# Halving whole rows instead of strided reductions, and softmax sums inverted on ScalarE ahead of the value product, in a hybrid mLSTM and differential-attention step on eight cores

## What was changed

The reductions over the 8 key tiles (`mx`, `s_t_sum`, `p_m_sum`) become three additions or maxima of halves: 4 tiles with 4, 2 with 2, 1 with 1. The buffer for that of attention shares its place with `xo`, whose load moves from the key projections to just ahead of the first `wo` chunk and waits for the last `s_t_sum`. On TensorE the sum's product (`dsum`) goes ahead of the value product (`dval`). VectorE's `diff_sum` goes ahead of the sample sequence's work. The reciprocal of the sums leaves VectorE; ScalarE takes exp(-ln(sum)) in place of its copy.

```diff
--- before.py
+++ after.py
@@ -155,7 +155,9 @@
     cst = sb("cst", [P, NCST])
     vec = sb("vec", [P, NVEC])
     row = sb("row", [H, NROW - R_SEL])
+    xo_at = -(-nc.sbuf_base // 32) * 32
     xo = sb("xo", [P, KT, OWN])
+    halves_d = nc.alloc_sbuf_tensor_at("halves_d", [P, NKT // 2, 2 * NQ], F32, offset=xo_at)
     ho = sb("ho", [P, KT, OWN])
     ada_row = sb("ada_row", [P, 2, P])
     ones = sb("ones", [P, P])
@@ -260,6 +262,7 @@
     den = at_region(late, "den", [P, OWN])
     rstd_m = at_region(late, "rstd_m", [P, 2, 2 * OWN])
     rstd_d = at_region(late, "rstd_d", [P, 2, 2 * OWN])
+    halves_m = at_region(late, "halves_m", [P, NKT // 2, NQ])
 
     late = [reg_v_at, reg_v_end]
     both = at_region(late, "both", [P, 2, OWN])
@@ -350,6 +353,8 @@
                     sp.dma_start(wif[:], d_wif).then_inc(wif_loaded, 16)
                 if name == ("kv", 1):
                     sp.dma_start(cst[:], d_cst).then_inc(cst_loaded, 16)
+                if name == ("wo", 0):
+                    sp.wait_ge(*V.after("s_t_sum", H - 1))
                     sp.dma_start(xo[:], d_xo).then_inc(xo_loaded, 16)
                 if c >= SLOTS:
                     old = CHUNKS[c - SLOTS]
@@ -713,6 +718,11 @@
                 mm.then_inc(*T.step("dall", h))
 
             def diff_values(h):
+                product("dsum", h)
+                pe.wait_ge(*V.after("s_t_sum", h))
+                if reused("dsum", h):
+                    pe.wait_ge(*freed("dsum", h))
+                pe.matmul(bank("dsum", h)[:, 0:2 * NQ], ones[:], s_t_sum[:], start=True, stop=True).then_inc(*T.step("dsum", h))
                 pe.wait_ge(*A.after("p_d", h))
                 product("dval", h)
                 if reused("dval", h):
@@ -722,11 +732,6 @@
                     mm = pe.matmul(out[:, 0:2 * NQ], v_d[:, t, h, :], s_t[:, t, :, :].rearrange("p m q -> p (m q)"),
                                    start=(t == 0), stop=(t == NKT - 1))
                 mm.then_inc(*T.step("dval", h))
-                product("dsum", h)
-                pe.wait_ge(*V.after("s_t_sum", h))
-                if reused("dsum", h):
-                    pe.wait_ge(*freed("dsum", h))
-                pe.matmul(bank("dsum", h)[:, 0:2 * NQ], ones[:], s_t_sum[:], start=True, stop=True).then_inc(*T.step("dsum", h))
 
             def sample_keys():
                 pe.wait_ge(k_gathered, 16 * NPG)
@@ -1150,7 +1155,9 @@
                 out = bank("dsum", h)
                 if h:
                     act.wait_ge(*V.after("dval", h - 1))
-                act.activation(sum_d[:].rearrange("p m q -> p (m q)"), out[:, 0:2 * NQ], ACT.Copy).then_inc(*A.step("dsum", h))
+                act.activation(sum_d[:].rearrange("p m q -> p (m q)"), out[:, 0:2 * NQ], ACT.Ln).then_inc(*A.step("dsum_ln", h))
+                act.wait_ge(*A.after("dsum_ln", h))
+                act.activation(sum_d[:], sum_d[:], ACT.Exp, scale=-1.0).then_inc(*A.step("dsum", h))
                 if h == H - 2:
                     sample_sum()
             for i in range(2):
@@ -1381,7 +1388,11 @@
                     dve.tensor_tensor(p_m[:, t0:t1, :], out[:, 0:(t1 - t0) * NQ].rearrange("p (t q) -> p t q", q=NQ), dec_w[:, t0:t1, :], ALU.mult).then_inc(*V.step("ms", h, i))
                 V.also("p_m", h)
                 dve.wait_ge(*V.after("p_m", h))
-                dve.tensor_reduce(p_m_sum[:], p_m[:].rearrange("p t q -> p q t"), AX_X, ALU.add).then_inc(*V.step("p_m_sum", h))
+                dve.tensor_tensor(halves_m[:], p_m[:, 0:4, :], p_m[:, 4:8, :], ALU.add).then_inc(*V.step("p_m_4", h))
+                dve.wait_ge(*V.after("p_m_4", h))
+                dve.tensor_tensor(halves_m[:, 0:2, :], halves_m[:, 0:2, :], halves_m[:, 2:4, :], ALU.add).then_inc(*V.step("p_m_2", h))
+                dve.wait_ge(*V.after("p_m_2", h))
+                dve.tensor_tensor(p_m_sum[:], halves_m[:, 0, :], halves_m[:, 1, :], ALU.add).then_inc(*V.step("p_m_sum", h))
 
             def mlstm_out(h):
                 if h:
@@ -1406,6 +1417,14 @@
                     out = bank("tk", h, i)
                     dve.tensor_tensor(wk[:, 4 * i:4 * i + 4, :], out.rearrange("p (t n) -> p t n", t=4), w_col[:, 4 * i:4 * i + 4, h].unsqueeze(2).broadcast_to((P, 4, DH)), ALU.mult).then_inc(*V.step("tk", h, i))
 
+            def halve(dst, op, name, h):
+                s = s_t[:].rearrange("p t m q -> p t (m q)")
+                dve.tensor_tensor(halves_d[:], s[:, 0:4, :], s[:, 4:8, :], op).then_inc(*V.step(name + "_4", h))
+                dve.wait_ge(*V.after(name + "_4", h))
+                dve.tensor_tensor(halves_d[:, 0:2, :], halves_d[:, 0:2, :], halves_d[:, 2:4, :], op).then_inc(*V.step(name + "_2", h))
+                dve.wait_ge(*V.after(name + "_2", h))
+                dve.tensor_tensor(dst, halves_d[:, 0, :], halves_d[:, 1, :], op).then_inc(*V.step(name, h))
+
             def diff_logits(h):
                 if h:
                     dve.wait_ge(*T.after("dval", h - 1))
@@ -1418,7 +1437,7 @@
                     dve.scalar_tensor_tensor(out=s_t[:, t0:t1, m, :], in0=out[:, 0:(t1 - t0) * NQ].rearrange("p (t q) -> p t q", q=NQ), scalar=DQK ** -0.5, in1=mask[:, t0:t1, :], op0=ALU.mult, op1=ALU.add).then_inc(*V.step("ds", h, m, i))
                 dve.wait_ge(*V.after("ds", h, 1, i))
                 dve.wait_ge(*A.after("ds", h, 1, i - 1))
-                dve.tensor_reduce(mx[:], s_t[:].rearrange("p t m q -> p m q t"), AX_X, ALU.max).then_inc(*V.step("mx", h))
+                halve(mx[:].rearrange("p m q -> p (m q)"), ALU.max, "mx", h)
 
             def diff_diag(h):
                 dve.wait_ge(*T.after("dmax", h))
@@ -1442,14 +1461,12 @@
                 dve.wait_ge(*A.after("p_d", h))
                 if h:
                     dve.wait_ge(*T.after("dsum", h - 1))
-                dve.tensor_reduce(s_t_sum[:], s_t[:].rearrange("p t m q -> p (m q) t"), AX_X, ALU.add).then_inc(*V.step("s_t_sum", h))
+                halve(s_t_sum[:], ALU.add, "s_t_sum", h)
 
             def diff_out(h):
                 dve.wait_ge(*A.after("dsum", h))
-                dve.reciprocal(sum_d[:], sum_d[:]).then_inc(*V.step("sum_inv", h))
                 dve.wait_ge(*T.after("dval", h))
                 out = bank("dval", h)
-                dve.wait_ge(*V.after("sum_inv", h))
                 dve.tensor_tensor(o_d[:].rearrange("p m q -> p (m q)"), out[:, 0:2 * NQ], sum_d[:].rearrange("p m q -> p (m q)"), ALU.mult).then_inc(*V.step("dval", h))
                 dve.wait_ge(*V.after("dval", h))
                 dve.scalar_tensor_tensor(out=hd[:, h, Q0:OWN], in0=o_d[:, 1, :], scalar=neg_lam, in1=o_d[:, 0, :], op0=ALU.mult, op1=ALU.add).then_inc(*V.step("o_sum", h))
@@ -1525,9 +1542,9 @@
                 key_weights(h)
                 diff_shift(h)
                 mlstm_out(h)
+                diff_sum(h)
                 (lambda: None, sample_logits, sample_shift, lambda: None)[h]()
                 (lambda: None, sample_diag, lambda: None, lambda: [sample_state(i) for i in range(H)])[h]()
-                diff_sum(h)
                 diff_out(h)
 
             def branch(name, src, r):
```

## What the kernel has to compute

```python
def diff_attend(q1, q2, k1, k2, v, mask, lam):
    s1 = jnp.where(mask, jnp.einsum('bqhd,bkhd->bhqk', q1, k1) * DQK_D ** -0.5, -jnp.inf)
    s2 = jnp.where(mask, jnp.einsum('bqhd,bkhd->bhqk', q2, k2) * DQK_D ** -0.5, -jnp.inf)
    a = jax.nn.softmax(s1, axis=-1) - lam * jax.nn.softmax(s2, axis=-1)
    return jnp.einsum('bhqk,bkhv->bqhv', a, v)
...
    # mLSTM, one head
    num = jnp.einsum('btsh,bshv->bthv', s, vb) + ...
    den = jnp.sum(s, axis=2) + ...
    h = num / jnp.maximum(jnp.abs(den), jnp.exp(-m_t))[..., None]
```

## Where the time went without the edit

| what | value |
|---|---|
| time, median of 3 (lowest to highest) | 600.99 us (599.97 to 601.49) |
| span of the profiled execution, slowest core (core 0) | 583.1 us |
| spans of the 8 cores | 575.3 to 583.1 us |
| busy in the span: TensorE, VectorE, ScalarE | 93%, 53%, 27% |
| head loop, about 278 to 398 us; TensorE busy in 290:400 | 103.5 of 110 us |
| granted TensorE clock in 320:330, 360:370, 370:380 (1.00 in most other slices of the loop) | 0.71, 0.84, 0.65 |
| a 32-matmul `fill` projection in the loop, most / those in the low stretches | 3.67 to 3.88 us / 5.53 and 6.84 us |
| exponential of `s_t` on ScalarE, mean of one | 1,938 ns |
| reciprocal of `sum_d` on VectorE, mean of one | 1,778 ns |
| reduction `p_m_sum` on VectorE, mean of one | 2,047 ns |
| ScalarE: Copy of `sum_d`; Ln and Exp of a 268-column norm | 388 ns; 475 and 426 ns |
| ScalarE table loads in 278:425 | 3, beside the two Sigmoids and the Ln of `rstd_d` between them |

### Its profile

One profiled execution on the slowest core, in us unless ns is written; L12 is line 12 of the kernel. 1 busy time (PEld: TensorE's weight loads), 2 busy tenths in 40 slices (PEclk: granted clock), 3 DMA queues, 4 the chain that ended last, 5 costly groups with the idle time before them and its releaser, 6 DMA issues.

```text
span 583.1 us, 11327 instructions; the slowest of 8 cores (575.3 to 583.1 us)
## 1 busy us (share of the span) xinstructions
PE 540.6 (93%) x4240; PEld 521.9 (90%) x4240; DVE 311.9 (53%) x692; ACT 158.2 (27%) x402; POOL 22.9 (4%) x23
## 2 busy tenths in 40 slices
PE   1669999999999999999999989999998999999994
PEld 0458899999999999999889888998997999999994
DVE  1379669377775567721879487565404444443003
ACT  3556641121111122015251324124325311111002
POOL 0043200000000000004000000000000000000000
PEclk9968999999999999998999899699997999999998
DMA  8969710405160642629621122023679888888871
GB/s 232 314 223 332 245 46 28 145 2 173 45 217 17 202 133 85 210 84 298 207 74 73 72 74 74 6 101 123 210 251 328 294 289 289 289 289 289 289 249 38
DMA packets 15188, 101.10 MB, mean 173 GB/s; under 512 B 1924, under 2 KB 2056, under 8 KB 3488
## 3 DMA queue, kind: packets, MB, share of 16 engines
q1 hardware_dynamic: 14400, 98.23, 50.4%
q0 software_dynamic: 720, 2.14, 1.2%
q10 hardware_dynamic: 16, 0.02, 0.0%
HBM read 98.70 MB, written 1.68 MB: 172 GB/s over the span
## 4 chain that ended last, share of the span: by engine, by line
PE 80%; DVE 7%; DMA 4%; issue 4%; ACT 3%; POOL 1%; DVEq 0%; SPq 0%; ACTq 0%; POOLq 0%
PE ps L516 31%; PE ps L417 25%; PE ps L950 7%; DMA x<-x_prefix 3%; PE ps L665 2%; PE ps L453 2%; PE ps L618 2%; DVE x L1293 2%; DVE s_t_sum L1445 1%; PE ps L872 1%; PE ps L921 1%; PE ps L722 1%; PE ps L532 1%; PE ps L432 1%; DMA w_raw<-weights 1%
## 5 line engine op out<-in xcount | busy, mean ns | idle before, releaser
L516 PE MATMUL ps<-h_hi,w_hi 128*128 128x344 f32 (+1 forms) x384 | 83.6, 326 | 0.4 <-ACT g_i L1034 0.4
L516 PE MATMUL ps<-h_lo,w_hi 128*128 128x344 f32 (+1 forms) x384 | 81.5, 320 | 0.0
L516 PE MATMUL ps<-h_hi,w_lo 128*128 128x344 f32 (+1 forms) x384 | 81.1, 319 | 0.0
L417 PE MATMUL ps<-h,w_raw 128*128 128x134 f32 x640 | 73.6, 277 | 0.0
L417 PEld LDWEIGHTS ps<-h,w_raw 128*128 128x128 f32 x640 | 73.5, 189 | 0.0
L1269 DVE SCALAR_TENSOR_TENSOR v_d<-w_raw,vec,v_d 128x256 f32<-128x256 f32 x168 | 67.6, 477 | 0.1
L516 PEld LDWEIGHTS ps<-h_lo,w_hi 128*128 128x128 f32 x384 | 64.7, 189 | 0.0
L516 PEld LDWEIGHTS ps<-h_hi,w_lo 128*128 128x128 f32 x384 | 64.4, 189 | 0.0
L516 PEld LDWEIGHTS ps<-h_hi,w_hi 128*128 128x128 f32 x384 | 63.5, 189 | 0.9 <-issue 0.8
L417 PE MATMUL ps<-ho,w_raw 128*128 128x134 f32 x448 | 60.4, 299 | 0.0
L417 PEld LDWEIGHTS ps<-ho,w_raw 128*128 128x128 f32 x448 | 58.6, 209 | 0.6 <-issue 0.4
(11 more groups left out here) (263 smaller groups left out, 746.9 us busy)
## 6 DMA issues: line engine op xcount, KB each, us to landing
w_raw<-weights SPq DMA_DIRECT2D x87, 1024.0 KB, 6.8
x<-x_prefix SPq DMA_DIRECT2D x4, 1028.0 KB, 13.3
cst<-consts SPq DMA_DIRECT2D x1, 586.0 KB, 13.1
xo<-x_own SPq DMA_DIRECT2D x1, 536.0 KB, 14.9
y<-y SPq DMA_DIRECT2D x2, 268.0 KB, 2.1
state<-state_C POOLq DMA_DIRECT2D x1, 512.0 KB
C_prompt<-C_out SPq DMA_DIRECT2D x1, 258.0 KB, 6.9
C_sample<-C_outs SPq DMA_DIRECT2D x1, 258.0 KB, 7.0
```

Source lines behind the costliest of these rows:

```text
L417: mm = pe.matmul(out, w[:, k, :], rhs[:, k, :], start=(k == 0), stop=(k == kt - 1), skip_group_check=True)
L516: mm = pe.matmul(bank(*name, i)[:, 0:CUTS[i + 1] - CUTS[i]], w[:, k, :], xh[:, k, CUTS[i]:CUTS[i + 1]], start=first, stop=last)
```

## A guess before measuring

The prediction took TensorE to bound the head loop, busy 103.5 of 110 us. Removing 6.6 us of its waits, less 2.3 us of new ones, nets 4.3 us; it predicted 596.3 us, range 590 to 600.5.

## Timing with the edit

Change in run time: -1.1%.

The changed kernel took 593.01 us (median of 4, 592.66 to 595.59) beside 601.24 us (median of 4, 599.97 to 602.96): ratio 0.9885, interval 0.9863 to 0.9908. The medians are 8.2 us apart; the interval stands for 5.5 to 8.2 us.

The account below looks back on a forecast made before the run.

Parts of the forecast that it names:

- That TensorE sets the pace of the loop: Head loop: TensorE is busy for 103.5 of 110 us, so VectorE's savings count only where TensorE waited for it.
- The four waits that the prediction listed: Head loop, TensorE: 2.2 us for sums, 2.2 and 1.0 us for banks, 1.2 us for diagonals; all 6.6 us should go.
- The size of a halved sum: VectorE, head loop: three whole-row steps take about 2.0 us, 2.4 us with starts and gaps, against 3.87 us for a strided reduction.
- No table load for the logarithm: ScalarE: the Ln of the mLSTM norm already follows exponentials without a table load, so none was expected for the new Ln.
- The reciprocal of 1.78 us a head: Leaves VectorE for an Ln and an Exp of about 0.5 us each on ScalarE, hidden behind 3.5 us of values.
- the sum of 4.3 us: Net gain forecast in the head loop: 6.6 us of TensorE's waits removed, less 2.3 us of new waits.
- new ones ahead of the values: TensorE, before the value product: chain of about 7.0 us against 6.2 us of work, about 0.8 us in three heads, 2.3 us.
- The low clock: In 320:330 and 360:380 it costs some 8 us; counted as nothing but a wider lower side of the range.
- the hope of a lower time: Head loop: less waiting may remove part of the some 8 us that the low clock costs; no gain counted.
- The way to a slower kernel: New waits before the values bring another low stretch of about 4.5 us and bank waits stay: about 605 us; slower 0.08.

## Afterwards

### Why the prediction was right, and where its sum was off

The main cause of the gain: halving takes VectorE's three reductions out of TensorE's way. With the halving alone the head loop fell from 117.1 to 110.7 us (medians of eight cores), as far as with the whole change (110.6 us), and TensorE's waits in it from 7.2 to 3.2 us; with everything but the halving the loop rose to 121.9 us, and the kernel took 589.0 us beside 583.6 us of the kernel before. On one chip and at one clock the whole change took 578.05 us beside 584.67 us. The new order and the inversion took another 1.8 us of waits away (1.4 us left).

- That TensorE sets the pace of the loop, and that only its waits for VectorE count: right. The four waits that the prediction listed (for the sums, twice for the banks behind the normalized values, for the diagonals, 6.6 us) are gone on every core. In 278:412 VectorE had 8 reductions of 3.87 us and 4 of 2.05 us in the trace before; most of the time saved became VectorE's idle time: 17.5 us ahead of the normalized values, where 7.9 us had stood ahead of the reciprocal.
- The size of a halved sum, estimated at 2.4 us: three steps of 1,243, 700 and 429 ns, 2.37 us, and two gaps of 0.1 us, so 2.6 us from start to end. The Trainium skill, VectorE: DVE Perf Modes, rules for kernel authors, calls `tensor_reduce` the slowest VectorE operation and advises restructuring; 3.87 against 2.37 us for the same sum agrees.
- No table load for the logarithm, expected none: right, three loads of 1,283 ns before and after; Ln 387 and Exp 420 ns.
- The reciprocal of 1.78 us a head was credited as part of what the change takes off. That step fails as a cause: with the reciprocal back on VectorE and the sum's product ahead of the values, the loop is 109.5 us and no wait on the normalized values returns. With the sum's product put back behind the values and the inversion left on ScalarE, the waits are zero and the time 576.4 us beside 583.6 us of the kernel before, no worse than the change. Either of the two hides the chain from sum to normalized values; neither is needed beside the other.
- The step that was mis-sized is the sum of 4.3 us, 6.6 us of waits less 2.3 us of new ones ahead of the values. In the loop the waits were 7.2 us, with the 0.5 us for the maximum and some 0.2 us of issue that were left out, and the new ones are 0.3 to 2.5 us by core, 1.4 us in the median, so the waits give 7.2 - 1.4 = 5.8 us. (The forecast of 596.3 us is 4.7 us below the 601.0 us that it set out from; for the 0.4 us beyond the sum the prediction names no term.) The new waits were reckoned from products at full clock; on core 6 of the changed kernel's first trace the same products took 7.7 us instead of 6.2 us at a low clock, and no wait was left in that head.
- The low clock was left out of the sum. Taking the loop without a wait and at full clock, 104.5 us (one core with the sum behind the values), from the medians leaves 117.1 - 104.5 - 7.2 = 5.4 us before and 110.6 - 104.5 - 1.4 = 4.7 us after. It moved little (TensorE's mean busy time for the same products, another measure of it, fell by 1.8 us), so leaving it at the edge of the range was sound. That fewer waits bring fewer falls of the clock, which the hope of a lower time rested on, is not shown: without any wait the clock was still 0.94 to 0.95 on seven of eight cores.
- The two comparisons have medians 8.2 and 6.6 us apart, with intervals that stand for 5.5 to 8.2 us and 6.1 to 9.7 us, so no difference between them is shown. The loop is 117.1 - 110.6 = 6.5 us shorter, which lies in both; of this the waits are 5.8 us, and the rest is low clock by the way it was reckoned.
- The way to a slower kernel, new waits ahead of the values and one more low stretch of some 4.5 us, is real: with everything but the halving those waits were 5.9 us on one core, all waits grew by only 0.4 us in the mean, and TensorE's busy time with the same products grew by 3.4 us at a lower clock. With the halved sums it did not come about; that the new waits bring the low stretch is not shown.

### What to carry to other kernels

Halve whole rows instead of reducing over a strided axis where another engine waits for the result, and do it before moving work between engines: the same reordering went with a loss of 5 us under the slow reduction and with none under the fast one. Before a product is put ahead of another, compare the chain that feeds it with the work that the engine has until then (here 7.5 against 6.2 us at full clock); a place behind, with the inversion on an idle engine, had no wait at all. Compare two traces by stage and clock, and do not take a wait that is small before as all it can be: that for the maximum, 0.5 us before, was 1.4 us on most cores when others had gone.

### What the runs showed of the hardware

One kernel ran its MLP at two clocks: 876 matmuls in 100 us at 1.00, and 769 at a mean of 0.86, which in windows of 2 us was 0.81 or 1.00 but for the windows of a change (0.90 to 0.96), so for part of the time between TensorE's levels of 1.2 and 2.4 GHz; TensorE was busy throughout in both. The Trainium skill, TensorE: Matmul & The Clock Gate, section on seeing it yourself, tells of a peak-current limiter at 13/16 of the clock, 81.2%, once three cores of a die run dense matmuls. The 0.81 agrees; but all eight cores ran the same dense products at 1.00 in the seven other traces, so here that load alone did not bring it.

In the loop the clock fell to the lower of the two levels with no idle time of TensorE recorded ahead. Windows of core 0 with the sum behind the values:

```profile
288.00:290.00 2.00, 2.00 (x18) 1.93 (x16) 1.89 (x8) 0.00 (x0) 0.00 (x0) 1.00 0.91 377
290.00:291.00 1.00, 1.00 (x7) 0.82 (x6) 0.74 (x2) 0.00 (x0) 0.00 (x0) 1.00 0.08 25
292.00:294.00 2.00, 2.00 (x11) 2.00 (x11) 2.00 (x2) 0.02 (x1) 0.00 (x0) 0.50 0.00 0
296.00:298.00 2.00, 2.00 (x20) 2.00 (x19) 1.90 (x3) 2.00 (x8) 0.00 (x0) 1.00 0.00 0
```

Ahead of the fall TensorE is recorded as busy in every window, with the mLSTM products and the diagonals' products, some of them 2 to 4 columns wide; 11 matmuls in 2 us at 0.50 stand beside 20 at 1.00.
